# Router logits from unnormalised residual rows, top two by pairwise comparisons, and a first expert that starts on half of its rows

**Trace summary.** One profiled execution on the slowest core, in us unless ns is written; L12 is line 12 of the kernel. 1 busy time (PEld: TensorE's weight loads), 2 busy tenths in 40 slices (PEclk: granted clock), 3 DMA queues, 4 the chain that ended last, 5 costly groups with the idle time before them and its releaser, 6 DMA issues.

```text
span 1492.4 us, 31419 instructions
## 1 busy us (share of the span) xinstructions
PE 1388.7 (93%) x14205; PEld 864.9 (58%) x14205; DVE 477.2 (32%) x697; ACT 344.8 (23%) x502; POOL 102.5 (7%) x128
## 2 busy tenths in 40 slices
PE   6999999999999999799997777999999999999765
PEld 4898889999878889535533113335345345345122
DVE  4775685555468668502000000010020020010021
ACT  4545753333454566200000000000000000000000
POOL 5502000010032000300000000000000000000100
PEclk9999999999999999899999999999999999999998
DMA  9645455655555427799999999999999999999995
GB/s 292 214 148 128 132 193 198 243 201 198 175 165 176 134 93 295 298 362 400 419 417 418 420 418 418 419 417 418 419 418 418 418 418 419 399 418 418 414 417 213
DMA packets 134938, 470.11 MB, mean 315 GB/s; under 512 B 10160, under 2 KB 66384, under 8 KB 106128
## 3 DMA queue, kind: packets, MB, share of 16 engines
q1 hardware_dynamic: 131248, 457.10, 78.6%
q0 software_dynamic: 2176, 6.29, 1.8%
q10 hardware_dynamic: 1376, 4.66, 0.8%
HBM read 462.38 MB, written 9.57 MB: 316 GB/s over the span
## 4 chain that ended last, share of the span: by engine, by line
PE 70%; SPq 17%; DMA 6%; DVE 4%; issue 1%; POOL 1%; ACT 1%; DVEq 0%; ACTq 0%; POOLq 0%
PE bank L1782 22%; PE bank L1804 12%; PE bank L1476 11%; PE bank L1477 10%; PE bank L1478 10%; SPq L616 9%; SPq L621 6%; DMA w_hi<-in_moe_w_down 2%; DMA w_slot<-in_moe_w_gu 1%; DMA w_slot<-in_w_in 1%; DMA w_slot<-in_moe_w_down 1%; SPq L661 1%; PE bank L1512 1%; PE bank L1541 1%; DVE w_slot_lo L515 1%
## 5 line engine op out<-in xcount | busy, mean ns | idle before, releaser
L1782 PE MATMUL bank<-w_slot,a 128*32 128x384 f32 (+1 forms) x4704 | 455.8, 540 | 34.5 <-DMA w_slot<-in_moe_w_gu 33.8
L1782 PEld LDWEIGHTS bank<-w_slot,a 128*32 128x32 f32 x4704 | 151.6, 110 | 333.9 <-issue 249.1
L515 DVE TENSOR_TENSOR w_slot_lo<-w_slot,w_hi_lo 128x2048 fp32r<-128x2048 f32 (+1 forms) x93 | 209.3, 2258 | 108.0 <-ACT w_hi_lo L508 107.2
L508 ACT CAST w_hi_lo<-w_slot 128x2048 fp32r<-128x2048 f32 (+1 forms) x93 | 174.0, 1877 | 126.5 <-PE bank L1478 113.3
L1383 DVE TENSOR_TENSOR a<-a,bank 128x512 f32<-128x512 f32 (+1 forms) x16 | 9.9, 620 | 585.4 <-PE bank L1782 585.4
L1804 PE MATMUL bank<-w_slot,b 128*32 128x256 f32 x2688 | 152.0, 380 | 13.3 <-DMA w_slot<-in_moe_w_down 13.3
L1476 PE MATMUL bank<-w_hi_lo,a_lo 128*128 128x512 f32 x312 | 123.3, 395 | 9.5 <-DVE a_lo L1077 4.7
L1804 PEld LDWEIGHTS bank<-w_slot,b 128*32 128x32 f32 x2688 | 85.6, 110 | 78.0 <-DMA w_slot<-in_moe_w_down 25.6
L1476 PE MATMUL bank<-b_lo,w_hi_lo 128*128 128x256 f32 x448 | 127.0, 283 | 0.8 <-DVE b_lo L1077 0.8
L1477 PE MATMUL bank<-b_lo,w_hi_lo 128*128 128x256 f32 x448 | 126.8, 283 | 0.0
L1478 PE MATMUL bank<-b_lo,w_slot_lo 128*128 128x256 f32 x448 | 126.8, 283 | 0.0
(11 more groups left out here) (196 smaller groups left out, 1241.1 us busy)
## 6 DMA issues: line engine op xcount, KB each, us to landing
w_slot<-in_moe_w_gu SPq DMA_DIRECT2D x112, 1024.0 KB, 26.1
w_slot<-in_moe_w_gu SPq DMA_DIRECT2D x112, 768.0 KB, 19.3
w_slot<-in_moe_w_down SPq DMA_DIRECT2D x80, 1024.0 KB, 23.8
w_slot<-in_w_in SPq DMA_DIRECT2D x44, 1024.0 KB, 5.1
w_slot<-in_ffn_w_gu SPq DMA_DIRECT2D x22, 1024.0 KB, 5.0
w_hi<-in_moe_w_gu SPq DMA_DIRECT2D x16, 1024.0 KB, 26.6
w_slot<-in_moe_w_down SPq DMA_DIRECT2D x32, 512.0 KB, 24.0
w_hi<-in_moe_w_down SPq DMA_DIRECT2D x16, 1024.0 KB, 22.7
```

The source lines that it names most:

```text
L508: nc.scalar.copy(hi_slot[n % HI_RING][:, 0:WIDTH[n]], raw[:, 0:WIDTH[n]]).then_inc(hi_ready, 1)
L515: eng.tensor_tensor(lo, raw, hi, ALU.subtract).then_inc(lo_ready, 1)
L1782: last = nc.tensor.matmul(bank[first_bank + b][s * TOKENS:(s + 1) * TOKENS, 0:width], pickedT[:, c, b * TOKENS:(b + 1) * TOKENS], w[:, s * ...
```

**Timings so far.**

| | us |
|---|---|
| median of three runs (1496.57, 1497.49, 1500.15) | 1497.49 |
| the profiled execution, its own time | 1494.15 |
| its span in the trace | 1492.4 |
| PE busy in the span | 1388.7 (93%) |
| PEld busy | 864.9 (58%) |
| DVE busy | 477.2 (32%) |
| ACT busy | 344.8 (23%) |
| POOL busy | 102.5 (7%) |

**Reference program.**

```python
def rms_norm(x, g):
    y = xf * lax.rsqrt(jnp.mean(xf * xf, axis=-1, keepdims=True) + EPS)
    return (y * g.astype(jnp.float32)).astype(x.dtype)

def moe_swiglu(h, w_router, w_gu, w_down):          # h = rms_norm(x, norm_gains[1, 1])
    logits = (ht @ w_router).astype(jnp.float32)     # 256 x 8
    top_val, top_idx = lax.top_k(logits, TOP_K)      # TOP_K = 2
    top_w = jax.nn.softmax(top_val, axis=-1)
    gates = sum over the two of one_hot(top_idx) * top_w
    for e in range(N_EXPERTS):
        out = out + gates[:, e:e + 1] * swiglu(ht, w_gu[e], w_down[e])
```

**Modification.**

1. The norm's root is left out of the router's input. TensorE transposes x itself, as each half row is added (12 transposes into banks 4 to 6 and half of 7 and then the last four). VectorE and ScalarE copy them to SBUF as plain fp32. `norm_apply` and `hT_hi` of this half layer are gone.
2. The router's weights are multiplied by the gains once, in layer 0, and widened to 32 columns (24 of them zero). The logits are then eight fp32 matmuls in four column strips, two per strip; two more matmuls with a matrix of ones add the strips and turn the result around at once.
3. The top two come from all pairwise comparisons: five VectorE steps replace `greatest` twice.
4. Ranks go ahead of counts on TensorE; the gates are worked out after the sort (`weigh_tokens`); the selection matrix of expert 0 is compared with shifted numbers, directly from the first rank step.
5. h for the gather is x times the root, without the gain, written by ScalarE (two of 128x1024). The load of the gain row and GpSimd's two multiplications are gone. The gain is applied when picked rows are copied out: eight activations of one 96-column strip each, with a per-partition scale, in the place of two copies, for every expert.
6. Expert 0's gather goes to banks 6 and 7, its first four tiles wait for the first half of the rows only, and the fifth for the second half.
7. The table of constants in SBUF is 184 columns wider (its load, line 601, was 182 KB).

The diff, cut to its core:

```diff
+RANK_SHIFT = 1000.0
+C_SUM = C_SPARE + 2 * BLOCKS
+C_BELOW = C_SUM + EXPERTS
+C_SECOND = C_BELOW + EXPERTS * EXPERTS
+C_SHIFTED = C_SECOND + 2 * EXPERTS
+C_BAND = C_SHIFTED + SLOTS
...
-        router_hi, router_lo = sb("router_hi", DC * EXPERTS, F32R), sb("router_lo", DC * EXPERTS, F32R)
+        router_wide = sb("router_wide", DC * TOKENS)
...
-            pool.wait_ge(gain_row_loaded, 16)
-            pool.wait_ge(xT_done, 4 * 2 * DEPTH)
-            for b in range(BLOCKS):
-                nc.gpsimd.tensor_tensor(h[:, b, :], h[:, b, :], gain_row, ALU.mult).then_inc(h_scaled, 1)
...
+                norm_squares(2 * layer + 1)
                 if layer == DEPTH - 1:
-                    act.wait_ge(merged_ready, DEPTH * DC)
-                    act.dma_start(gain_row, norm_gains[layer, 1].partition_broadcast(P)).then_inc(gain_row_loaded, 16)
-                norm_squares(2 * layer + 1)
+                    break
                 hT_hi(2 * layer + 1)
...
+            act.wait_ge(xT_done, 4 * (2 * DEPTH - 1) + 3)
+            nc.scalar.copy(xT[:, 1, 0:4, :].rearrange("p c t -> p (c t)"), bank[6][:, :]).then_inc(xT_copied[1], 1)
+            act.wait_ge(xT_done, 4 * 2 * DEPTH)
+            nc.scalar.copy(xT[:, 1, 4:6, :].rearrange("p c t -> p (c t)"), bank[7][:, 0:2 * P]).then_inc(xT_copied[1], 1)
+            for b in range(BLOCKS):
+                act.wait_ge(rstd_ready, BLOCKS * (2 * DEPTH - 1) + b + 1)
+                nc.scalar.activation(h[:, b, :], x[:, b, :], ACT.Copy, scale=rstd[:, b:b + 1]).then_inc(h_scaled, 1)
...
-                    nc.scalar.copy(pickedT[:, 4 * g:4 * g + 4, 0:n],
-                                   bank[g][:, 0:4 * SLOTS].rearrange("p (c t) -> p c t", c=4)[:, :, 0:n])\
-                        .then_inc(picked_ready, 1)
+                    for c in range(4 * g, 4 * g + 4):
+                        at = c % 4 * SLOTS
+                        last = nc.scalar.activation(pickedT[:, c, 0:n], bank[first_bank + g][:, at:at + n], ACT.Copy,
+                                                    scale=gains[:, 2 * DEPTH - 1, c:c + 1])
+                    last.then_inc(picked_ready, 1)
...
+            def scale_router():
+                nc.vector.memset(router_wide[:, :], 0.0).then_inc(router_zeroed, 1)
+                dve.wait_ge(router_loaded, 16)
+                dve.wait_ge(router_zeroed, 1)
+                nc.vector.tensor_tensor(router_scaled[:, :, 0:EXPERTS], router,
+                                        gains[:, 2 * DEPTH - 1, :].unsqueeze(2).broadcast_to([P, DC, EXPERTS]), ALU.mult)\
+                    .then_inc(router_ready, 1)
...
                 add_residual(2 * layer, last_tile)
+                if layer == DEPTH - 1:
+                    break
                 norm_apply(2 * layer + 1)
...
+            for half in range(2):
+                dve.wait_ge(xT_done, 4 * (2 * DEPTH - 1) + half + 1)
+                nc.vector.tensor_copy(xT[:, 0, 4 * half:4 * half + 4, :].rearrange("p c t -> p (c t)"), bank[4 + half][:, :])\
+                    .then_inc(xT_copied[0], 1)
+            dve.wait_ge(xT_done, 4 * 2 * DEPTH + 1)
+            nc.vector.tensor_copy(xT[:, 1, 6:8, :].rearrange("p c t -> p (c t)"), bank[3][:, 0:2 * P]).then_inc(xT_copied[0], 1)
+            dve.wait_ge(logit_parts_done, 1)
+            nc.vector.tensor_copy(logit_parts, bank[0][:, 0:SEQ]).then_inc(logit_parts_ready, 1)
             dve.wait_ge(logits_done, 1)
             own(nc.vector.tensor_copy(lg, bank[0][:, SEQ:SEQ + BLOCKS * EXPERTS].rearrange("p (b e) -> p b e", b=BLOCKS)))
+            own(nc.vector.tensor_tensor(won, lg.unsqueeze(2).broadcast_to(square_shape),
+                                        lg.unsqueeze(3).broadcast_to(square_shape), ALU.is_ge))
+            own(nc.vector.tensor_tensor(won, won, below.unsqueeze(1).broadcast_to(square_shape), ALU.mult))
+            own(nc.vector.tensor_tensor(lost, won, won.rearrange("p b e f -> p b f e"), ALU.subtract))
+            own(nc.vector.tensor_reduce(beats, lost, AX_X, ALU.add))
+            nc.vector.tensor_tensor(sel, beats, at_second.unsqueeze(1).broadcast_to([P, BLOCKS, EXPERTS]), ALU.is_le)\
+                .then_inc(sel_ready, 1)
+            own(nc.vector.tensor_tensor(is_first, beats, at_first.unsqueeze(1).broadcast_to([P, BLOCKS, EXPERTS]), ALU.is_equal))
+            dve.wait_ge(sel_ready, 1)
+            own(nc.vector.tensor_tensor(is_second, sel, is_first, ALU.subtract))
...
+            dve.wait_ge(rank_done, 1)
+            own(nc.vector.scalar_tensor_tensor(out=rank, in0=bank[2][:, 0:BLOCKS * EXPERTS].rearrange("p (b e) -> p b e", b=BLOCKS),
+                                               scalar=RANK_SHIFT, in1=sel, op0=ALU.add, op1=ALU.mult))
+            nc.vector.tensor_tensor(choose, shifted.unsqueeze(1).broadcast_to([P, BLOCKS, SLOTS]),
+                                    over_slots(rank[:, :, 0]), ALU.is_equal).then_inc(choose_ready, 1)
+            nc.vector.tensor_scalar(rank_x, rank.rearrange("p b e -> p e b"), -RANK_SHIFT, None, ALU.add).then_inc(ranks_ready, 1)
+            dve.wait_ge(count_done, 1)
+            nc.vector.tensor_copy(count, bank[1][:, 0:EXPERTS]).then_inc(expert_rank, 1)
+            own(nc.vector.tensor_tensor(cand, is_second, is_first, ALU.subtract))
+            own(nc.vector.tensor_tensor(cand, cand, lg, ALU.mult))
+            own(nc.vector.tensor_reduce(gap, cand, AX_X, ALU.add))
+            dve.wait_ge(rstd_ready, BLOCKS * 2 * DEPTH)
+            nc.vector.tensor_tensor(gap, gap, rstd[:, :], ALU.mult).then_inc(gap_ready, 1)
+            nc.vector.memset(gate_now, 0.0).then_inc(last_y_copied, 1)
...
                 nc.vector.tensor_copy(who[:, :], key).then_inc(who_ready, 1)
+                weigh_tokens()
...
+            for b in range(BLOCKS):
+                for half in range(2):
+                    pe.wait_ge(x_ready, 4 * (k - 1) + 2 * b + half + 1)
+                    for c in range(4):
+                        split = b == BLOCKS - 1 and half == 1
+                        place = bank[3][:, (c - 2) * P:(c - 1) * P] if split and c >= 2 else bank[4 + 2 * b + half][:, c * P:(c + 1) * P]
+                        last = nc.tensor.transpose(place, x[:, b, (4 * half + c) * P:(4 * half + c + 1) * P], ident)
+                        if c == 3 or (split and c == 1):
+                            last.then_inc(xT_done, 1)
             pe.wait_ge(router_ready, 1)
+            for half in range(2):
+                pe.wait_ge(xT_copied[0], 2 + half)
+                pe.wait_ge(xT_copied[1], 1 + half)
+                for s in range(STREAMS):
+                    c = 4 * half + s
+                    last = nc.tensor.matmul(bank[0][s * TOKENS:(s + 1) * TOKENS, 0:SEQ], router_scaled[:, c, :], xT[:, :, c, :],
+                                            start=half == 0, stop=half == 1)
+            last.then_inc(logit_parts_done, 1)
+            pe.wait_ge(logit_parts_ready, 1)
             for b in range(BLOCKS):
+                last = nc.tensor.matmul(bank[0][:, SEQ + b * EXPERTS:SEQ + (b + 1) * EXPERTS],
+                                        logit_parts[:, b * P:(b + 1) * P], sum_parts, start=True, stop=True)
             last.then_inc(logits_done, 1)
             pe.wait_ge(sel_ready, 1)
+            nc.tensor.matmul(bank[2][:, 0:EXPERTS], tri, sel[:, 0, :], start=True, stop=True)
+            nc.tensor.matmul(bank[2][:, EXPERTS:2 * EXPERTS], tri, sel[:, 1, :], start=True, stop=False)
+            nc.tensor.matmul(bank[2][:, EXPERTS:2 * EXPERTS], ones, sel[:, 0, :], start=False, stop=True).then_inc(rank_done, 1)
+            nc.tensor.matmul(bank[1][:, 0:EXPERTS], ones, sel[:, 0, :], start=True, stop=False)
+            nc.tensor.matmul(bank[1][:, 0:EXPERTS], ones, sel[:, 1, :], start=False, stop=True).then_inc(count_done, 1)
...
                         if kind == "g" and part == 0 and c == 0:
-                            pe.wait_ge(picked_ready, item * 2 + 2)
+                            pe.wait_ge(picked_ready, 1 if first and e == 0 else item * 2 + 2)
+                        if first and e == 0 and kind == "g" and part == 0 and c == DC // 2:
+                            pe.wait_ge(picked_ready, 2)
```

More of the change, by code:

```diff
@@ L78 @@
 SCATTER_BANKS = ((3, 4, 5, 2), (6, 7, 0, 1))
+PICK_BANK = 6
 SINGLES = 4
+RANK_SHIFT = 1000.0
 C_IDENT = 0
@@ L314, in build @@
         gains = gainT[:, :].rearrange("p (k c) -> p k c", c=DC)
-        router, *router_parts = [v[:, :].rearrange("p (c e) -> p c e", c=DC) for v in (router_sb, router_hi, router_lo)]
+        router, router_scaled = [v[:, :].rearrange("p (c e) -> p c e", c=DC) for v in (router_sb, router_wide)]
         ss = head_ss[:, :].rearrange("p (b h) -> p b h", b=BLOCKS)
@@ L324, in build @@
         iota = cst[:, C_IOTA:C_IOTA + SLOTS]
-        spare_row = cst[:, C_SPARE:C_BAND]
+        spare_row = cst[:, C_SPARE:C_SUM]
+        sum_parts = cst[:, C_SUM:C_BELOW]
+        below = cst[:, C_BELOW:C_SECOND].rearrange("p (e f) -> p e f", f=EXPERTS)
```

(17 more changed lines are left out.)

91 lines of the change are left out of this document (37 added, 54 removed).

**After the run.** Change in run time: -0.44%.

The changed kernel takes 1491.84 us (median of 8 runs, 1488.30 to 1494.26). The kernel before, run beside it on the same chip, takes 1498.58 us (8 runs, 1494.62 to 1502.19). The ratio is 0.9956 with a 95% interval of 0.9940 to 0.9971: faster by 6.7 us. A second measurement of the same pair gave 0.9963 (0.9947 to 0.9979). The forecast was 1490.2 with a range of 1485 to 1495, from a median of 1497.49 for the kernel before; 1.1 of the 1.6 us between forecast and result is that the kernel before now has 1498.58.

A forecast was written before the change was run, and what follows sets the result against it. Everything after expert 0's start hangs on it, behind a 22 us router stage of mostly waiting engines. 7.7 - 0.4 = 7.3 us takes 1494.15 to 1486.9 us profiled, 1490.2 against the median; range 1485 to 1495.

The forecast's parts named there:

- the anchor: Start of adding the fourth residual tile, ahead of the router stage; at 607.40 us before, taken as unmoved by the change.
- 5, VectorE's copy and comparisons: VectorE's copy of the logits, three tensor operations, a reduction and `sel`: 1.7 us in place of 2.8.
- 7, gather begins: After rank step and selection matrix, the gather for expert 0 starts at 615.4 in place of 622.47, 7.1 us earlier.
- 8, gather: TensorE's 32 records gathering expert 0's rows; kept at the old 6.34 us, ending at 621.7.
- 9, expert 0 begins: Expert 0 starts right behind the gather, at about 621.75, 7.7 us earlier.
- The term for the constants: Start of the run: 94 KB more constants load ahead of the third weight tile, a cost of 0.4 us.
- The third tile lands 0.4 us later: Sign of being right: at the run's start the third weight tile, waited on until 27.8 us before, lands 0.4 us later.
- Sooner at full clock: Rival, gather's half-speed part is shorter: gather 4 to 5.2 us, gain 8.5 to 10 us; chance 0.20.
- Part of the gain swallowed: Rival, logits' hand-overs or half clock, or dispatch writes delaying the stream: gain only 2.5 to 5 us; chance 0.17.
- Slower: Rival, clock stays at half into expert 0, each tile costing 2.6 us more; eight such tiles give 1511 us; chance 0.03.
- the clock rule: TensorE is throttled by default and sustained activity lifts it; with fewer matmuls, gather and first tiles could run at 1.2 GHz.
- the head start: Expert 0 starts on the first half of its rows; worth only the 0.65 us of copy, inside the sum.

The follow-up runs named there:

- after: The changed kernel itself, against the kernel before: 1491.84 us, ratio 0.9956; measured again 1489.71 us, ratio 0.9963.
- the filler: 14 transposes of the identity on TensorE during its wait for the comparisons, added to the changed kernel: 1487.08 us, ratio 0.9952 to the kernel before.

**Why the prediction held, point by point.**

The mechanism was the one predicted: expert 0's start sets the end. In all 14 profiles the part behind it is 861.35 to 863.84 us, whether the stage took 11.5 us or 22.1. It doesn't go with the stage's length: a straight line through the 14 gives 0.02 us of it for each microsecond of stage, within 0.13 either way. And of a delay of 3.9 us put in by hand, some 3.5 came out at the end.

By the steps, starts and ends measured from the anchor, in the first profile of after:

| step | predicted | measured |
|---|---|---|
| 1, transposes done | 2.0 | 1.71 |
| 2, copies of x end | 2.5 | 2.2 |
| 3, logit matmuls end | 3.4 | 3.13 |
| 4, logits copy begins | 4.5 | 4.32 |
| 5, VectorE's copy and comparisons | 1.7 | 1.8 |
| 6, count matmuls begin | 6.2 | 6.14 |
| 7, gather begins | 8.0 | 7.80 |
| 8, gather | 6.34 | 6.71 |
| 9, expert 0 begins | 14.35 | 14.44 |

Here no step is off by more than 0.4 us. Errors of both signs cancel: the front of the stage went faster than priced, and the gather, which I kept at its old length, was 0.4 longer, with nearly all of it at half clock. So the closeness is in part luck, of the execution too: with the stage's code unchanged, the counts came at half clock in five profiles, the gather began at 8.4 in the place of 8.0, and in one of them expert 0 began at 15.31, 1.0 us later than forecast. ScalarE's h ended 4.3 us after the anchor, under the bound of 5.1. The activations took 1.03 us for four, under the bound of 1.9. The Trainium skill, "ScalarE: Activation LUTs" (What ACT_TABLE_LOAD costs), gives for one activation 186 ns and 0.833 ns an element, 93 more for a pointer operand, and an overlap of 93 between neighbours: an estimate of 1.16 us for four of 96 elements, and the trace is 0.13 us below it.

**The stage gained 6.9 to 7.6 us where 7.7 were in the sum.** Three profiles of the old stage have 22.05, 22.08 and 21.31, two of the new 14.44 both. The runs as a whole gained 6.9 and 5.7, 6.2 together. What is missing is within the noise: the interval of the second measurement reaches to 7.9 us, and at equal mean clock it gives 6.7.

**The term for the constants (0.4 us) was not confirmed.** Added alone to the kernel before, the load gave a gain of 0.2 us, with an interval that holds both no cost and a cost of 0.4. "The third tile lands 0.4 us later" was a bad test: the tile landed at 29.58, 1.8 us later than before, and at 25.90 when the same kernel was profiled again.

**The prediction missed one thing about its own test.** It said that the chain would be line for line as before and 7 to 8 us earlier. In the profile expert 0 begins 3.9 us earlier, not 7 to 8, because the anchor itself came 3.7 us later. Taken as absolute times, the gather near 615, expert 0 near 621.7 and the logits by 612 all failed (618.86, 625.50 and 615.38); counted from the anchor they held. I had taken the time before the anchor as fixed; it differs from one execution to the next, between 605.38 and 614.63 in the 14 profiles.

**The rivals.** "Sooner at full clock" was not the changed kernel's case, but it is a real one: with the filler the gather took 3.78 us, near the 3.5 that I had for full clock all through. "Part of the gain swallowed" did not happen in the stage; the dispatch writes began 1.6 us after expert 0 and the rest of the run did not grow. "Slower" did not happen: the clock was 1.00 from expert 0's first window on. Of the clock rule that spoke against the change, this much came true: the granted clock was 0.50 in every window from 619 to 625, and the gather took 0.4 us more than before. Three parts that I priced only inside the sum have values now: the comparisons 0.9 us, the head start 1.2, and the root out of the path 4.1 up to the copy of the logits, part of it through the clock.

**What to carry to other kernels.**

When a stage of short dependent steps stands between two full ones, anchor the prediction on one event ahead of it and compare both profiles from there; absolute times of two executions also carry what happened earlier. A short wait of TensorE can cost twice, in itself and in the clock of the matmuls behind it (a wait of 1.87 us, and 2.9 us in the gather that the filler won back), so the worth of removing a wait is read together with the clock of the next windows, and in more than one profile. Moving loads that are needed late behind others, and a few useless matmuls in a wait, are worth a try: the kernel with both was 4.3 us faster than after by the means. The share of each is not shown, and the kernel with the loads alone had the same gain.

**What the runs showed of the hardware.**

The spread between executions of this one-core kernel goes with the granted clock. The clock falls for some time in the stretches at 8 to 40, 216 to 224 and 408 to 424 us (means of 0.67 to 0.79 in the windows shown), in some executions and not in others, with the code of before as with that of after. A run with 0.001 less mean clock is 0.91 us longer, over the 124 runs. Whether the clock makes a run longer, or a longer wait lowers the clock, these runs don't separate.

The Trainium skill, "TensorE: Matmul & The Clock Gate" (What's actually happening), says that the change of the clock varies from run to run, and that its cost is under 1% of a typical span. The trace agrees with both: the low clock in the gather costs 3 us of 1490, 0.2%. The change measured here is 0.4%, so next to it such a cost is not small.

The same filler held the clock through one gather and lost it in the middle of another, with TensorE busy in every window. In that one the fall cost about half of what the filler had won (5.41 us against 3.78 and 6.71). What decides between the two was not tried.
